# Angle doubling in one pass, input tables on GpSimd, and a new order of the opening of a two-layer hybrid decoder trunk

## The diff under test

- The angles: all doubled angles (theta times 1, 4, 8, ... ,128) and, in layer 0, the rotary angles are laid side by side, reduced on VectorE and turned by ScalarE in one Abs, one Sin and one Sin for the cosine. GpSimd had reduced two angles and squared the others out step by step.
- The input tables `bN` (`p_bv`, both parts) and the imaginary part of the C table go from VectorE to GpSimd; the copies `p_ct` go from ScalarE to VectorE. GpSimd's complex products work on both parts at once.
- The statistics of x, and the norm row, stand behind the split of the third unit (unit 2); the scaling of u comes after unit 2, and the store of u and its re-read at chunks 14, 15 and 18 instead of 8, 10 and 12. The lambda stages move to units 3 to 5.

```diff
...
     after(-1, "norm", "mix")
     if l == 0:
         after(-1, "p_dt", 0)
-    after(-1, "stats", "mix", 0)
-    after(-1, "stats", "mix", 1)
     if l == 0:
         after(-1, "p_angle", 0)
         after(-1, "p_cos", 0)
-        after(2, "lam", 0)
-        after(3, "lam", 1)
-        after(4, "p_params", 0)
-    after(1, "row")
+    for half in range(2):
+        after(-1 if l else 0, "stats", "mix", half)
+    if l == 0:
+        after(2, "u_out")
+        after(3, "lam_sum")
+        after(4, "lam_exp")
+        after(5, "lam")
+        after(13, "p_params", 0)
+    after(1 if l else 2, "row")
 
     def pre(tgt, u):
 
         after(u["ct"], "p_ct", tgt)
-        for r in range(2):
-            after(u["cv"][r], "p_cv", tgt, r)
+        after(u["cv"], "p_cv", tgt)
         after(u["b0"], "p_b0", tgt)
-        for r in range(2):
-            after(u["bv"][r], "p_bv", tgt, r)
         for n in range(2):
             after(u["k"][n], "p_k", tgt, n)
         for n in range(8):
             after(u["bt"][n // 2], "p_bt", tgt, n)
 
     if l == 0:
-        pre(0, dict(ct=0, cv=(1, 2), b0=3, bv=(4, 5), k=(5, 6), bt=(6, 7, 7, 8)))
+        pre(0, dict(ct=-1, cv=2, b0=4, k=(5, 6), bt=(6, 7, 7, 8)))
         first = FIRST[0]
         after(up0 + 6, "p_params", 1)
         after(up0 + 7, "p_dt", 1)
         after(up0 + 7, "p_angle", 1)
         after(up0 + 8, "p_cos", 1)
-        pre(1, dict(ct=up0 + 10, cv=(up0 + 12, up0 + 13), b0=up0 + 15, bv=(up0 + 16, up0 + 18),
+        pre(1, dict(ct=up0 + 10, cv=up0 + 12, b0=up0 + 14,
                     k=(up0 + 20, up0 + 21), bt=(up0 + 22, up0 + 23, up0 + 24, up0 + 25)))
     else:
...
-        DT, LD, DEC4, T1, T2, LBM = (small[:, i, :] for i in (0, 1, 12, 35, 36, 6))
+        DT, LD, DEC4, T1, T2 = (small[:, i, :] for i in range(5))
         RDEN, DECAY = DT, LD
-        TH, KK, THR, SIN, COS = (small[:, i:i + 2, :] for i in range(2, 12, 2))
-        THA = TH
-        POWERS = small[:, 13:19, :].rearrange("p (r n) i -> p r n i", r=2)
-        FACTORS = small[:, 19:29, :].rearrange("p (r n) i -> p r n i", r=2)
-        ROPE_ANGLE = rope[:, 1, :, :].rearrange("p t j -> p (t j)")
+        LB1, PART = small[:, 6:8, :], small[:, 8:12, :].rearrange("p (r n) i -> p r n i", r=2)
+        TH, THR, COS, SIN = (small[:, i:i + 8, :] for i in (12, 20, 28, 36))
+        THA, KK = TH, SIN
+        TURN = small[:, 28:44, :].rearrange("p (r n) i -> p r n i", r=2)
+        FACTORS = small[:, 44:60, :].rearrange("p (r n) i -> p r n i", r=2)
...
+        def products(tt, raw, r, f, n, parts, made, st):
+
+            q = [o[:, 0:n * STILES * GC].rearrange("p (n i c) -> p n i c", n=n, c=GC) for o in parts]
+            tt(q[0], spread(raw[:, r, :, :], n), places(FACTORS[:, 0, f:f + n, :], n)).then_inc(*st.mid())
+            tt(q[1], spread(raw[:, 1 - r, :, :], n), places(FACTORS[:, 1, f:f + n, :], n)).then_inc(*st.mid())
+            made()
+            for h in range(2):
+                yield slice(STATES * h, STATES * h + STATES), h, q
+
+        def cv_products(tt, t, r, parts, made, st):
+
+            for rows, h, q in products(tt, c_raw, r, 0, BL - 1, parts, made, st):
+                o = ct[rows, r, :, :].rearrange("p i (n h c) -> p n i h c", n=BL, h=2)[:, 1:BL, :, h, :]
+                yield tt(o, q[0][rows], q[1][rows], ALU.subtract if r else ALU.add)
+
+        def b_products(tt, r, f, n, parts, out, made, st):
+
+            for rows, h, q in products(tt, b_raw, r, f, n, parts, made, st):
+                yield tt(out(rows, GC * h), q[0][rows], q[1][rows], ALU.add if r else ALU.subtract)
...
-                    if c in (8, 10, 12):
-                        turn_u(l, c // 2 - 4, st)
+                    if c in (14, 15, 18):
+                        turn_u(l, (14, 15, 18).index(c), st)
...
+            def zero_b(st, t):
+
+                if t:
+                    pool.wait_ge(*st.at(*freed(0, "A3", ("turn_x", "mlp", 1))))
...
+                tt(TH[:, 1:1 + TAB_STEPS, :], TH[:, 0:1, :].broadcast_to([P, TAB_STEPS, STILES]),
+                   consts[:, 0:TAB_STEPS].unsqueeze(2).broadcast_to([P, TAB_STEPS, STILES]))\
+                    .then_inc(*st.sig(theta_ready, t + 1))
                 tt(T1, T1, T2, ALU.add).then_inc(*st.sig(sum_ready, t + 1))
                 pool.wait_ge(*st.mine())
-                tt(KK, TH, const(0)).then_inc(*st.mid())
-                pool.wait_ge(*st.mine())
-                tt(KK, KK, const(1), ALU.add).then_inc(*st.mid())
-                pool.wait_ge(*st.mine())
-                tt(KK, KK, const(1), ALU.subtract).then_inc(*st.mid())
-                pool.wait_ge(*st.mine())
-                turns = [small[:, 29 + 2 * i:31 + 2 * i, :] for i in range(3)]
-                for i in range(3):
-                    tt(turns[i], KK, const(2 + i)).then_inc(*st.mid())
-                pool.wait_ge(*st.mine())
-                for i in range(3):
-                    ins = tt(THR, THR if i else TH, turns[i], ALU.subtract)
-                    ins.then_inc(*st.sig(turn_ready, t + 1)) if i == 2 else ins.then_inc(*st.mid())
+                zero_b(st, t)
+
+                def product(o, f, g):
+
+                    tt(o, f, g[:, 0:1, :, :].broadcast_to([P, 2, 2, STILES])).then_inc(*st.mid())
+                    tt(PART, f, g[:, 1:2, :, :].broadcast_to([P, 2, 2, STILES])).then_inc(*st.mid())
                     pool.wait_ge(*st.mine())
-
-                def product(o, f, g, n):
-
-                    part = [small[:, 29 + 2 * i:29 + 2 * i + n, :] for i in range(4)]
-                    tt(part[0], f[0], g[0]).then_inc(*st.mid())
-                    tt(part[1], f[1], g[1]).then_inc(*st.mid())
-                    tt(part[2], f[0], g[1]).then_inc(*st.mid())
-                    tt(part[3], f[1], g[0]).then_inc(*st.mid())
-                    pool.wait_ge(*st.mine())
-                    tt(o[0], part[0], part[1], ALU.subtract).then_inc(*st.mid())
-                    tt(o[1], part[2], part[3], ALU.add).then_inc(*st.mid())
-                    pool.wait_ge(*st.mine())
-
-                def power(n):
-                    return [POWERS[:, r, n - 1:n, :] for r in range(2)]
-
-                def factor(i, n=1):
-                    return [FACTORS[:, r, i:i + n, :] for r in range(2)]
+                    tt(o[:, 0], o[:, 0], PART[:, 1], ALU.subtract).then_inc(*st.mid())
+                    ins = tt(o[:, 1], o[:, 1], PART[:, 0], ALU.add)
+                    return ins
...
+                product(factor(1, 2, 5), factor(0, 2, 7), factor(0)).then_inc(*st.mid())
+                pool.wait_ge(*st.mine())
+                product(factor(2, 2, 3), factor(0, 2, 7), factor(1)).then_inc(*st.mid())
+                pool.wait_ge(*st.mine())
+                product(factor(3, 2), factor(5, 2), factor(1)).then_inc(*st.sig(pow_ready, t + 1))
+                pool.wait_ge(*st.mine())
+                pool.wait_ge(*st.at(ct0_ready, t + 1))
+                twice = [bt[:, 1, 8 * i:8 * i + 8, :].rearrange("p i n -> p (i n)") for i in range(2)]
+                for h, ins in enumerate(cv_products(tt, t, 1, twice, lambda: pool.wait_ge(*st.mine()), st)):
+                    ins.then_inc(*st.sig(ct_ready[1], t + 1)) if h else ins.then_inc(*st.mid())
+                for r in range(2):
+                    pool.wait_ge(*st.mine())
+                    for h, ins in enumerate(b_products(tt, r, 3, BL, twice,
+                                                       lambda rows, c: bN[rows, r, :, :, c:c + GC].rearrange("p i j c -> p j i c"),
+                                                       lambda: pool.wait_ge(*st.mine()), st)):
+                        ins.then_inc(*st.sig(bv_ready[r], t + 1)) if h else ins.then_inc(*st.mid())
...
+                    n = 1 << k
+                    c = [TURN[:, r, 1 + k, :].unsqueeze(1).unsqueeze(3).broadcast_to([P, 2, STILES, n]) for r in range(2)]
+                    e, o = phase[:, :, :, 0:n], phase[:, :, :, n:2 * n]
+                    part = dv[:, :, :].rearrange("p t n -> p (t n)")[:, 0:2 * STILES * n]\
+                        .rearrange("p (r i n) -> p r i n", r=2, n=n)
+                    tt(o, e, c[0]).then_inc(*st.mid())
+                    tt(part, e, c[1]).then_inc(*st.mid())
                     pool.wait_ge(*st.mine())
-                    tt(o[0], o[0], part, ALU.subtract).then_inc(*st.mid())
+                    tt(o[:, 0], o[:, 0], part[:, 1], ALU.subtract).then_inc(*st.mid())
+                    ins = tt(o[:, 1], o[:, 1], part[:, 0], ALU.add)
+                    ins.then_inc(*(st.mid() if k + 1 < TAB_STEPS else st.sig(phase_ready, t + 1)))
...
+                    n = angles(t)
+                    fn(THA[:, 0:n, :], THR[:, 0:n, :], ACT.Abs).then_inc(*st.mid())
+                    fn(SIN[:, 0:n, :], THR[:, 0:n, :], ACT.Sin).then_inc(*st.mid())
                     act.wait_ge(*st.mine())
-                    fn(COS, THA, ACT.Sin, scale=-1.0, bias=eps[:, 1:2]).then_inc(*st.sig(cs_ready))
-                    if t == 0:
```

(172 more changed lines are left out.)

72 lines of the change are left out of this document (7 added, 65 removed).

## The computation

```python
for l in range(DEPTH):                      # 2
    h = rmsnorm(x, norm_mix[l])
    u, sq, sk, sv, dq, dk, dv, gate_logits = split(h @ w_in[l])
    # branch A: S5, 32 groups of 16 channels, 64 complex states each
    dt = exp(log_dt); lam_bar = exp(lam * dt)
    b_bar = ((lam_bar - 1) / lam)[..., None] * bmat
    bu = einsum('gpc,blgc->blgp', b_bar, u)
    states = scan(lam_bar, bu)
    y = real(C @ states) + d_skip * u
    y_ssm = glu(gelu(y) @ ssm_w_glu)
    # branch B: stick-breaking attention on sq, sk, sv
    # branch C: differential attention with partial rotary on dq, dk, dv
    ...
    x = x + sum(sigmoid(gates) * proj) @ w_out[l]
    x = x + cross_attention(rmsnorm(x), mem)
    x = x + square(relu(rmsnorm(x) @ w_up[l])) @ w_down[l]
return rmsnorm(x, norm_final)
```

## Where the time went without the edit

| | before |
|---|---|
| median of 3 runs | 1093.74 us (1093.61 to 1093.97) |
| the profiled execution | 1096.48 us |
| its span | 1094.8 us |
| mean granted clock of TensorE | 0.985 |
| TensorE busy | 1029.5 us (94%) |
| VectorE busy | 736.7 us (67%) |
| ScalarE busy | 573.4 us (52%) |
| GpSimd busy | 176.7 us (16%) |

### Profiler output for the unedited kernel

The page is one execution under the profiler, slowest core; times in us unless marked ns, Lnnn a source line. Parts: engine busy times, 40 slices in busy tenths (PEclk is TensorE's granted clock), DMA queues, the critical chain, the costliest instruction groups (busy, mean ns, idle before and its releaser), DMA issues. The chain is left out here.

```text
span 1094.8 us, 18335 instructions
## 1 busy us (share of the span) xinstructions
PE 1029.5 (94%) x7096; PEld 937.9 (86%) x7096; DVE 736.7 (67%) x1061; ACT 573.4 (52%) x868; POOL 176.7 (16%) x304
## 2 busy tenths in 40 slices
PE   5778999999999899999989999999999989999996
PEld 4766889989998799988979878998998979899995
DVE  4884975878875565887465579478787647555554
ACT  6446445546765555546554454554637546444442
POOL 5993300000000003997000011000000000000000
PEclk9889999999999999999999999999999999999998
DMA  7253336645554366654556543465565445666661
GB/s 281 97 173 95 98 120 194 201 141 174 176 175 149 96 232 182 189 172 136 172 173 189 163 130 97 135 213 154 155 181 175 146 135 160 190 189 192 182 188 74
DMA packets 58022, 177.21 MB, mean 162 GB/s; under 512 B 14160, under 2 KB 16208, under 8 KB 57680
## 3 DMA queue, kind: packets, MB, share of 16 engines
q1 hardware_dynamic: 57792, 176.04, 52.2%
q10 hardware_dynamic: 144, 0.00, 0.0%
HBM read 172.87 MB, written 3.15 MB: 161 GB/s over the span
## 5 line engine op out<-in xcount | busy, mean ns | idle before, releaser
L1295 DVE TENSOR_TENSOR s_w_lo<-s_raw,s_w_hi 128x1024 fp32r<-128x1024 f32 x312 | 377.3, 1238 | 146.7 <-ACT s_w_hi L898 143.0
L898 ACT ACTIVATE s_w_hi<-s_raw 128x1024 fp32r<-128x1024 f32 x312 | 321.0, 1054 | 215.2 <-PE p_T L1821 130.5
L1819 PE MATMUL p_T<-s_hT_hi,s_w_hi 128*128 128x256 f32 x1088 | 313.4, 288 | 12.0 <-DVE s_w_lo L1295 11.9
L1820 PE MATMUL p_T<-s_hT_lo,s_w_hi 128*128 128x256 f32 x1088 | 310.0, 285 | 0.0
L1821 PE MATMUL p_T<-s_hT_hi,s_w_lo 128*128 128x256 f32 x1088 | 309.7, 285 | 0.0
L1819 PEld LDWEIGHTS p_T<-s_hT_hi,s_w_hi 128*128 128x128 f32 x1088 | 210.7, 194 | 17.6 <-issue 16.2
L1820 PEld LDWEIGHTS p_T<-s_hT_lo,s_w_hi 128*128 128x128 f32 x1088 | 210.8, 194 | 0.4
L1821 PEld LDWEIGHTS p_T<-s_hT_hi,s_w_lo 128*128 128x128 f32 x1088 | 210.9, 194 | 0.0
L1819 PE MATMUL p_A<-s_w_hi,s_bT_hi 128*128 128x512 f32 x320 | 125.2, 391 | 2.4 <-DVE s_bT_lo L1295 2.4
L1820 PE MATMUL p_A<-s_w_lo,s_bT_hi 128*128 128x512 f32 x320 | 124.7, 390 | 0.0
L1821 PE MATMUL p_A<-s_w_hi,s_bT_lo 128*128 128x512 f32 x320 | 124.6, 389 | 0.0
(11 more groups left out here) (263 smaller groups left out, 1685.5 us busy)
## 6 DMA issues: line engine op xcount, KB each, us to landing
s_raw<-in_weights SPq DMA_DIRECT2D x312, 512.0 KB, 3.6
s_bt<-in_mem_t SPq DMA_DIRECT2D x2, 1024.0 KB, 6.1
s_st_y<-in_x_t SPq DMA_DIRECT2D x2, 512.0 KB, 6.9
s_x<-in_x SPq DMA_DIRECT2D x1, 1024.0 KB, 10.6
s_vN<-in_ssm_bc SPq DMA_DIRECT2D x2, 512.0 KB, 8.9
u_turn<-s_st_y SPq DMA_DIRECT2D x4, 256.0 KB, 3.8
s_uB<-u_turn SPq DMA_DIRECT2D x8, 128.0 KB, 3.4
s_bt<-in_mem SPq DMA_DIRECT2D x1, 1024.0 KB, 5.9
```

What stands on the lines that cost most here:

```text
L898: return nc.scalar.activation(o, i, f, **kw)
L1295: return V.tensor_tensor(o, i0, i1, op)
L1819: mm(o, lhi, rhi, start=first, stop=False, **kw)
L1820: mm(o, lhi, rlo, start=False, stop=False, **kw)
```

## Timing with the edit

Change in run time: +1.9%.

| | before | after |
|---|---|---|
| median | 1093.86 us (1093.61 to 1095.09, 4 runs) | 1115.57 us (1113.32 to 1116.86, 4 runs) |
| ratio, with its 95% interval | 1 | 1.0194 (1.0175 to 1.0212) |
| profiled execution / its span | 1096.48 / 1094.8 us | 1113.32 / 1111.6 us |
| mean granted clock of TensorE | 0.985 | 0.978 |
| TensorE busy | 1029.5 us | 1029.4 us |

The kernel became 1.9% slower. GpSimd was given some 32 us of products in each layer and its busy time fell all the same, as it no longer squares the angles out step by step; VectorE gave those products away and its busy time rose by 25 us. The medians differ by 21.7 us, the spans of the two profiled executions by 16.8 us: the traces can place only the latter.

What follows compares the result with a forecast made beforehand. TensorE, busy for 94% of the span, was taken as the bound. Gains of 8, 7 and 2, and 3 to 5 us (gross about 23), less 3 and 1 to 2 us, gave net about 19 us: 1074.5 us, range 1065 to 1085.

Steps and rivals of the forecast that it cites:

- the stand-still at 24 to 28 us: Opening: with the third unit split ahead of the statistics, nearly 6.5 us idle and about 2 us reduced clock go: 8 us.
- The time of the products on GpSimd: Opening: one input table about 12.7 us on GpSimd, three tables about 35 us, started near 27 us, ending near 62 us.
- that work leaves VectorE: TensorE's stand-still from 64 to 70 us: VectorE's 5.3 us on the first input table goes, gaining 7 us idle, about 2 us clock.
- shorter idle pieces: TensorE between 40 and 64 us, some behind a weight load held up in the queue: 3 to 5 us more gain.
- about 23: Gross gain in us forecast for the first 100 us, before costs of new waits and the small B table.
- The middle term: Stand-still from 64 to 70 us: input table work leaves VectorE, gaining 7 us of idle time and about 2 us of clock.
- new waits behind tables that GpSimd makes too late: Opening: GpSimd's tables end near 62 us, close to when unit 7's transposes want them; 3 us of new waits taken.
- 1 to 2 us of delay: Opening: cost forecast where VectorE delays the small B table, 1 to 2 us.
- under 1 us either way: MLP of layer 0, where layer 1's tables are made: TensorE nearly always busy, so an effect under 1 us.
- The way to a slower kernel: GpSimd's broadcast products take twice the estimate, input tables arrive near 97 us, TensorE waits 30 us: about 1100 us; slower 0.05.
- the 19 us that I summed: Net gain forecast, almost all in the first 100 us: about 23 us gross less new waits and small B table delay.

## Afterwards

### Why the prediction was wrong

**The main cause.** The kernel became slower (1115.57 against 1093.86 us) because GpSimd's long two-input operations and VectorE's two-input operations hold each other up, and VectorE makes the low part of every weight chunk that TensorE waits for. With the products back on VectorE the kernel took 1103.92 us (ratio 1.0066 in place of 1.0194); with GpSimd's phase table in addition held until those products were done it took 1086.57 us (ratio 0.9923). With 24 products on GpSimd that nobody read, a pair of weight splits went from 2.4 to between 3.4 and 3.8 us. The time above the kernel before that is left with the products back (0.7%) goes with the phase steps. How much they cost in the changed kernel itself, beside the products, was not measured alone; the stretch from the first addition to x to the end of the MLP of layer 0 lost 14.4 us, of which 7.9 us came back when only layer 1's products left GpSimd.

**What held.** TensorE is the bound, and the stand-still at 24 to 28 us went with the new order of the opening: TensorE was busy for 19.5 of the 20 us from 20 to 40 us, before 13.5. The time of the products on GpSimd was close as well, in part by luck: I had 35 us and an end near 62 us, and they took 32.2 us, from 29.1 to 61.3 us, but the products proper were cheaper than I priced them (4.7 to 5.1 us for one input table, I had 7.6) and the sums dearer (6.0 to 6.6 us, I had 5.0).

**The step that failed: "that work leaves VectorE", so VectorE is free.** The prediction summed its gain from 8 us for the stand-still at 24 to 28 us, 7 us of idle time and 2 us of clock from the products that leave VectorE, and 3 to 5 us from shorter idle pieces. (These terms make 20 to 22 us; "about 23" was wrong by itself, but by little beside the miss.) The middle term failed. VectorE's remaining work grew instead: from 29 to 62 us three pairs of splits took 15.0 us in place of 7.5, the two products and the two sums of the C table's real part 5.09 and 5.58 us in place of 1.83 and 1.94. VectorE got rid of 15.4 us of products and sums (six pairs before, 1.86 to 3.21 us each), and in the first 100 us its busy time rose all the same, from 65.0 to 74.5 us. From 40 to 60 us TensorE was busy for 7.7 us, before 16.4. It waited 12.3 us at one place, for a low part that stood behind the C table on VectorE, and restarted at a granted clock of 0.50 (1.2 GHz), having done nothing from 44 us on. I had looked for new waits behind tables that GpSimd makes too late. There were none: those tables came in time, and the splits did not. Of VectorE's own small B table I had expected 1 to 2 us of delay; TensorE waited 7.2 us for it, from 64 us on, and restarted at half clock again.

The Trainium skill, page "SBUF — State Buffer", section "Who interferes with whom", says that a VectorE instruction with two SBUF inputs contends with a GpSimd instruction that reads SBUF, and that one with at most one SBUF input, outside the two-port modes, does not. The traces agree for the operations of 29 to 62 us: those with one input in a PSUM bank kept 0.69 us, and a weight split beside GpSimd's fills, which only write, took 1.22 us at 19.0 us. A conversion of 128x2 elements, with one input, was held up by such a fill all the same; it is taken up in the last section.

**The MLP: "under 1 us either way".** It lost 14.4 us. I read a TensorE that was busy for 19.8 of 20 us as one that nothing there could slow. But VectorE was busy for 17.9 and 19.0 us of the 20 in the windows at 460 and 480 us before the change, with 1 to 2 us left; after it TensorE was busy for 9.0 us of the 20 from 460 us on. A stretch in which the second engine is 90% full has no room for operations that take twice their time.

**The way to a slower kernel: a direction right, a mechanism wrong.** The prediction named contention with VectorE, gave a slower kernel 0.05 and about 1100 us, and let GpSimd be the one that suffers, so that its tables come near 97 us. They came at 61.3 us. Both engines suffer (GpSimd's phase product of 128x1024 took 2.78 us beside weight splits, 1.92 us without), and the one that counts is VectorE.

**What the change is worth without most of the hold-up.** With the products on VectorE and the phase table held, the opening gains 9.9 us in the traces (first addition to x at 292.8 in place of 302.7 us); the medians differ by 8.4 us. Of the 19 us that I summed, 9 us hung on the products leaving VectorE, which this kernel does not do. In it TensorE still waits 7.5 us for the small B table, which VectorE makes among all the others. The first matmul also starts 2.0 us later than in the kernel before (11.5 against 9.5 us), a cost that the prediction left out; with the rotary angles scaled later it started at 9.7 us and the time stayed the same (1086.76 against 1086.57 us).

### What to carry to other kernels

Before work is moved from VectorE to GpSimd, look at what VectorE does in that stretch: where both read two inputs from SBUF, the move may not free VectorE. Here it doubled the time of what stayed (a split from 1.25 to 2.54 us), and that was the operation that fed TensorE. Two-input work of GpSimd belongs where VectorE is idle or reads PSUM; one wait that held the phase table back was worth as much (1.4%) as the move of the products had cost (1.3%). And a stretch in which TensorE shows no idle time is not safe when the engine that feeds it is 90% busy.

### What the runs showed of the hardware that I had not expected

- Small GpSimd operations are nearly harmless and large ones are not. Before, GpSimd was also busy for 9.5 of the 10 us from 50 us on, but with operations of 128x16 to 128x64, and VectorE's pair of splits kept 2.40 us; beside operations of 64x768 to 128x1024 it took 4.6 to 5.5 us, and beside the added products of 128x512 in the MLP of the kernel before 3.4 to 3.8 us.
- The hold-up is mutual. GpSimd's product of 128x1024 took 1.92 us at 77.6 us of the kernel after, where VectorE was idle, and 2.78 us at 499.4 us of the same kernel, beside weight splits.
- A tiny conversion can wait for a fill. Moved ahead of the first split, VectorE's conversion of 128x2 integers took 2.37 us at 5.17 us, in place of 0.17 us, and ended when GpSimd's fill of the C table had (4.00 + 3.51 us):

```profile
5.17 2.37 DVE L1281 CAST s_stat<-s_stat 128x2 f32<-128x2 int32 x1 [3.17 <-DMA s_stat<-in_positions]
7.56 1.79 DVE L1287 TENSOR_SCALAR s_small<-s_stat 128x2 f32<-128x2 f32 x8
```

```profile
4.00 3.51 POOL L752 MEMSET s_ct<- 128x4096 f32 x1
7.44 1.83 POOL L753 MEMSET s_kt<- 128x2048 f32 x1
```

With the scalings behind it (1.79 us in place of 0.66) it put off the first matmul by 2 us; placed later they gave no measurable time (1086.76 against 1086.57 us). The same section of the Trainium skill's page "SBUF — State Buffer" counts conversions, copies and tensor_scalar in a two-port mode among those that contend with GpSimd. The conversion and the scalings fit that, though no run shows their mode; the weight split at 19.01 us, two inputs beside a fill, was not held up (1.22 us).
